# Relative biases loaded from 128 shifted copies in HBM instead of turned by a reversed identity

### Which function is being tuned?

```
h = rms_norm(x) @ w_in                       # columns of A, B, C, D: queries, keys, values
A: stick-breaking attention                  # no bias
B: s = q k / 8 + t5_table[t5_bucket(k_pos - q_pos)]            # window of 128, with sinks
C: s = q k / sqrt(32) + t5_table[t5_bucket(k_pos - q_pos)]     # two softmaxes, p1 - lam * p2
D: s = q k / 8 + rel_table[clip(q_pos - k_pos, -128, 128) + 128]
x = x + concat(A, B, C, D) @ w_out
x = x + (silu(xn @ w_gate) * (xn @ w_up)) @ w_down
y = rms_norm(x)                              # the new keys and values are outputs too
```

### Which lines change?

The strips are stored to HBM as before and then copied there 128 times per mixer, into a scratch tensor of 3 x 128 x 4 x 384 floats (768 KB for each mixer). The bias loads read copy p from element 127 - p on, so they arrive in the final order. The six bias fills (a product and a copy each), `flip` and its setup go; GpSimd's masking of the biases waits for the load itself, two rounds before the mixer's first.

```diff
@@ -157,10 +157,6 @@
     def cached(m):
         yield Fill("cache", m, 0.5)
 
-    def biases(m):
-        for f in range(2):
-            yield Fill("bias", m, 0.9, 0, (f,))
-
     def mixed(big, small):
 
         big, small = list(big), list(small)
...
@@ -209,11 +205,11 @@
     pairs_of_tiles = ((0, 1), (2, 3), (4, 5), (6, 7), (8,))
     stand([*project_first("A"), *values("A", [0])], None)
     stand([*mixed(values("A", range(1, NT)), rows("A", *pairs_of_tiles)),
-           *mixed(project("C"), [*cached("A"), *biases("C")]), *values("C", [0])], "A")
+           *mixed(project("C"), cached("A")), *values("C", [0])], "A")
     stand([*mixed(values("C", range(1, NT)), rows("C", *pairs_of_tiles[:4])),
-           *mixed(project("D"), [*rows("C", (8,)), *cached("C"), *biases("D")]), *values("D", [0])], "C")
+           *mixed(project("D"), [*rows("C", (8,)), *cached("C")]), *values("D", [0])], "C")
     stand([*mixed(values("D", range(1, NT)), rows("D", *pairs_of_tiles[2:4])),
-           *mixed(project("B"), [*rows("D", (8,)), *cached("D"), *biases("B")]),
+           *mixed(project("B"), [*rows("D", (8,)), *cached("D")]),
            *cached("B"), *mixed(values_by_columns("B"), [*rows("B", (7,), (8,)), *values_turned("B", (0, 1, 2))]),
            *values_turned("B", (3, 4, 5), (6, 7, 8))], "D")
     return fills, slabs, place
...
@@ -523,6 +518,8 @@
         raw_loaded = [sem(f"raw_loaded{s}") for s in range(6)]
         y_stored = [sem(f"y_stored{s}") for s in range(4)]
 
+        skewed = nc.dram_tensor("skewed_dram", (3, P, 4, STRIP), F32, kind="Internal").ap()
+
         xp = x_prompt.rearrange("a (j p) d -> (a j) p d", p=P)
         xsm = x_sample.rearrange("a p d -> (a p) d")
 
...
@@ -639,7 +636,8 @@
             def load_hankel(m):
                 g = "BCD".index(m)
                 sp.dma_start(bias[:, BIAS_SLOT[m]],
-                             bass.AP(strips_dram.tensor, g * STRIP, [[1, P], [3 * STRIP, 4], [1, 2 * P]]))\
+                             bass.AP(skewed.tensor, g * P * 4 * STRIP + P - 1,
+                                     [[4 * STRIP - 1, P], [STRIP, 4], [1, 2 * P]]))\
                     .then_inc(hankel_in[m], 16)
 
             def store_rows(n):
...
@@ -681,6 +679,10 @@
             sp.wait_ge(strip_copied, 3)
             sp.dma_start(strips_dram, strips[0:4]).then_inc(strips_out, 16)
             sp.wait_ge(strips_out, 16)
+            for g in range(3):
+                sp.dma_start(skewed[g], bass.AP(strips_dram.tensor, g * STRIP, [[0, P], [3 * STRIP, 4], [1, STRIP]]))\
+                    .then_inc(skewed_out, 16)
+            sp.wait_ge(skewed_out, 48)
             load_hankel("C")
             load_hankel("D")
             load_cache("A")
...
@@ -876,12 +878,6 @@
                         for old in range(nb):
                             mm = pe.transpose(bank(b, P, P, (t * nb + old) * P), k_old[m][:, old, t * P:(t + 1) * P],
                                               ident[:])
-                else:
-                    if m == "C" and f.at == 0:
-                        pe.wait_ge(flip_ready, 2)
-                    pe.wait_ge(hankel_in[m], 16)
-                    src = bias[:, BIAS_SLOT[m], 2 * f.at:2 * f.at + 2].rearrange("p h n -> p (h n)")
-                    mm = pe.matmul(bank(b), flip[:], src, start=True, stop=True)
                 if part == parts - 1:
                     mm.then_inc(fill_ready, 1)
 
...
@@ -1190,9 +1186,6 @@
                 elif f.kind == "cache":
                     dst = k_old[m][:].rearrange("p t n -> p (t n)")
                     ins = act.copy(dst, bank(b, P if m == "B" else 512))
-                else:
-                    dst = bias[:, BIAS_SLOT[m], 2 * f.at:2 * f.at + 2].rearrange("p h n -> p (h n)")
-                    ins = act.copy(dst, bank(b))
                 ins.then_inc(fill_done, 1)
 
             for j in range(NT + 2):
...
@@ -1632,11 +1625,6 @@
             pool.memset(minus_one[:], -1.0).then_inc(ident_ready, 1)
             pool.wait_ge(ident_ready, 4)
 
-            pool.memset(flip[:], 0.0).then_inc(flip_ready, 1)
-            pool.wait_ge(flip_ready, 1)
-            pool.affine_select(out=flip[:], in_=flip[:], compare_op=ALU.not_equal, fill=1.0, base=1 - P,
-                               pattern=[[1, P]], channel_multiplier=1).then_inc(flip_ready, 1)
-
             def inverse_root(j, base, sq, ms, done, place=None):
 
                 n = rows_of(j)
...
@@ -1707,14 +1695,12 @@
 
             for r in range(rounds):
                 for m in "CDB":
-                    n = last_fill("bias", m)
-                    if spot[n][-1][0] + 1 == r:
-
-                        pool.wait_ge(fill_done, n + 1)
+                    if first_pair[m] - 2 == r:
+
+                        pool.wait_ge(hankel_in[m], 16)
                         own = bias[:, BIAS_SLOT[m]]
                         pool.memset(own[0:64, :, P + 64:2 * P], -NEG).then_inc(bias_ready, 1)
                         if m == "B":
-                            pool.wait_ge(inv_ready, inv_count[units_at(r - 1)[-1]])
                             pool.wait_ge(bias_ready, 3)
                             pool.memset(own[64:P, :, 0:64], -NEG).then_inc(bias_ready, 1)
                             pool.wait_ge(bias_ready, 4)
```

More of the change, by code:

```diff
@@ L326, in build @@
         ident = sb("ident", [P, P])
-        flip = sb("flip", [P, P])
         gain_attn = sb("gain_attn", [P, ND])
@@ L455, in build @@
         strips_out = sem("strips_out")
-        flip_ready = sem("flip_ready")
+        skewed_out = sem("skewed_out")
         swap_in = sem("swap_in")
```

### What does the profiler show before the change?

How to read it: one execution, slowest core, us unless ns; L and a number is a source line. 1 busy time by engine, 2 the same in 40 slices (tenths; PEclk the granted TensorE clock), 3 DMA queues, 4 the chain that set the end, 5 groups by cost and what they waited for, 6 DMA issues and landing times.

```text
span 1497.0 us, 23064 instructions
## 1 busy us (share of the span) xinstructions
PE 1450.3 (97%) x8862; PEld 1283.4 (86%) x8862; DVE 690.2 (46%) x1267; ACT 417.2 (28%) x1036; POOL 273.9 (18%) x428
## 2 busy tenths in 40 slices
PE   5999999999999989999999999999999999999996
PEld 4988887787878867778989899999999998989895
DVE  6326754665625245445452525344444434352516
ACT  4223445555546676533101010101000000101013
POOL 6324654443422121225000000000000000000002
PEclk8999999999999999999999999999999999999998
DMA  5321102100021023020411101011111110100003
GB/s 176 111 72 47 29 16 75 42 17 15 15 75 33 28 61 139 4 68 1 141 57 29 56 28 56 28 56 42 42 48 39 53 55 29 56 28 28 0 0 134
DMA packets 90480, 75.91 MB, mean 51 GB/s; under 512 B 5671, under 2 KB 83016, under 8 KB 90396
## 3 DMA queue, kind: packets, MB, share of 16 engines
q1 hardware_dynamic: 90412, 75.00, 16.3%
HBM read 64.06 MB, written 10.77 MB: 50 GB/s over the span
## 4 chain that ended last, share of the span: by engine, by line
PE 92%; DVE 3%; ACT 2%; POOL 1%; issue 1%; DMA 1%; SPq 0%; POOLq 0%; DVEq 0%; ACTq 0%
PE acc L799 26%; PE acc L801 25%; PE acc L800 24%; PE acc L946 6%; PE acc L970 3%; PE acc L1008 3%; PE acc L992 2%; PE acc L814 1%; PE acc L1116 1%; DVE low_z L1438 1%; DVE acc L1441 1%; DMA x_in<-in_x_prompt_dram 1%; PE acc L865 0%; PE acc L884 0%; POOL xlo L1655 0%
## 5 line engine op out<-in xcount | busy, mean ns | idle before, releaser
L799 PE MATMUL acc<-ohi,gu_hi 128*128 128x384 f32 (+1 forms) x1056 | 344.3, 326 | 1.8 <-issue 1.8
L801 PE MATMUL acc<-ohi,gu_lo 128*128 128x384 f32 (+1 forms) x1056 | 344.2, 326 | 0.0
L800 PE MATMUL acc<-olo,gu_hi 128*128 128x384 f32 (+1 forms) x1056 | 344.0, 326 | 0.0
L1318 ACT ACTIVATE silu<-acc 128x384 f32<-128x384 f32 (+1 forms) x66 | 31.2, 473 | 638.6 <-PE acc L801 638.6
L799 PEld LDWEIGHTS acc<-ohi,gu_hi 128*128 128x128 f32 x1056 | 198.2, 188 | 2.7 <-issue 2.2
L800 PEld LDWEIGHTS acc<-olo,gu_hi 128*128 128x128 f32 x1056 | 198.2, 188 | 0.4
L801 PEld LDWEIGHTS acc<-ohi,gu_lo 128*128 128x128 f32 x1056 | 198.2, 188 | 0.0
L1575 DVE TENSOR_TENSOR prod<-acc,silu 128x384 f32<-128x384 f32 (+1 forms) x66 | 35.3, 535 | 336.7 <-ACT silu L1318 336.7
L1595 DVE TENSOR_TENSOR x<-acc,x 128x512 f32<-128x512 f32 x198 | 134.5, 688 | 69.2 <-PE acc L801 64.4
L1646 POOL TENSOR_SCALAR meansq<-sumsq 128x1 f32<-128x1 f32 (+1 forms) x27 | 9.8, 364 | 800.6 <-ACT sq_junk L1144 768.6
L799 PE MATMUL acc<-xhi,win_hi 128*128 128x384 f32 (+1 forms) x384 | 133.4, 347 | 6.7 <-POOL xlo L1655 3.6
(11 more groups left out here) (207 smaller groups left out, 2441.2 us busy)
## 6 DMA issues: line engine op xcount, KB each, us to landing
win_raw<-in_w_in_dram SPq DMA_DIRECT2D x22, 512.0 KB, 3.9
gu_raw<-in_w_gate_dram SPq DMA_DIRECT2D x22, 512.0 KB, 3.9
gu_raw<-in_w_up_dram SPq DMA_DIRECT2D x22, 512.0 KB, 4.7
down_raw<-in_w_down_dram SPq DMA_DIRECT2D x22, 512.0 KB, 4.0
x_in<-in_x_prompt_dram SPq DMA_DIRECT2D x8, 512.0 KB, 6.8
wo_raw<-in_w_out_dram SPq DMA_DIRECT2D x8, 512.0 KB, 4.4
x<-in_x_prompt_dram SPq DMA_DIRECT2D x8, 512.0 KB, 5.5
out_dram<-k_rows SPq DMA_DIRECT2D x10, 256.0 KB, 2.2
```

Source lines behind the costliest of these rows:

```text
L799: pe.matmul(out, a_hi, b_hi, start=first, stop=False)
L800: pe.matmul(out, a_hi, b_lo, start=False, stop=False)
L801: return pe.matmul(out, a_lo, b_hi, start=False, stop=last)
L1318: act.activation(silu[:, q % 2, 0:n], bank(2 * (q % 2), n), ACT.Silu).then_inc(silu_done, 1)
```

### What were the times without the change?

| | |
|---|---|
| Median of 3 runs | 1500.61 us (1497.7 to 1502.89) |
| Span of the profiled execution | 1497.0 us |
| TensorE busy in the span | 1450.3 us (97%) |
| VectorE, ScalarE, GpSimd busy | 690.2, 417.2, 273.9 us |
| TensorE's share of the chain that ended last | 92% |
| Bias loads from HBM | 3 of 512 KB |
| Input projection slabs, 512 KB each | 3.9 us from issue to landing (median of 22) |

### What was predicted before the run?

TensorE was taken to set the pace, busy for nearly the whole attention stage. The sum was 1500.6 - 6.3 (six fills) + 1.5 (1 for the later slab, 0.5 for moved fills) = 1495.8, rounded to 1495.5 us, between 1490 and 1503.

### What happened to the run time?

The kernel needs nearly the same time, 0.22% more.

| | before | after |
|---|---|---|
| Median of 20 runs each | 1497.84 us (1494.58 to 1502.92) | 1502.26 us (1500.91 to 1503.74) |
| Span of the profiled execution | 1497.0 us | 1500.7 us |

The ratio after to before is 1.0022, 95% interval 1.0013 to 1.0031: about 3.3 us slower (0.0022 x 1497.84), where about 5 us faster was forecast (1495.5 us).

The account below looks back on a forecast made before the run.

Parts of the forecast that it names:

- Six products of 1.05 us, 6.3 us in all, off the path that sets the end: Attention stage, TensorE: removing the six small bias fills, 1.05 us each, was to save about 6.3 us.
- A mean loss of one microsecond for the copies in HBM and the later slab: DMA queue near the start: stores and wait send the input projection's slab 6 to 10 us later, costing 1 us.
- Fills that move by a place when six are gone may give back another 0.5 us or so: Attention stage: remaining fills shifting place once the six bias fills go, counted as a loss of 0.5 us or so.

### Why was the prediction wrong?

**The main cause.** The kernel became about 3.3 us slower (ratio 1.0022, 1.0013 to 1.0031) because the planner, with six small fills fewer, moved the large ones. One round of the attention of mixer C (round 33) was left with no piece of the projection. TensorE waited 2.58 us there for VectorE's probabilities, its granted clock fell to 1.2 GHz, and the next round's scores, value products and first half of its fill ran at half speed: from 285 to 297 us the mean clock was 0.58, a shortfall of 12 x 0.42 = 5.0 us. With one half of that fill put back into the empty round, and all else as changed, the kernel took 1495.13 us instead of 1502.26, and the clock stayed full from 285 to 297 us. With the places left alone and the same half computed twice, once as spare work in the empty round, it took 1496.67 us. Work was added there and taken away nowhere, and the next round, which starts at the same time in both traces, took 6.97 us instead of 10.93. So the larger part is the clock. The rest, 1.5 us by the medians and 4.0 by the ratios to the kernel before (0.9992 against 0.9965), is what moving the half gives over computing it twice: the balance of work between the two rounds.

**Six products of 1.05 us, 6.3 us in all, off the path that sets the end: right in sign, somewhat large.** With every other fill kept in its old round and only the six bias fills gone (the copies in HBM stay), the kernel took 1495.07 us, 0.30% less than before (interval 0.18 to 0.42%), that is 4.5 us (2.7 to 6.3), or 0.75 us a product. In the profiled executions it is 2.6 us: the spans are 3.6 us apart (1497.0 and 1493.4), but 1.0 of that was there at about 64 us (the same split at 64.23 and 63.26), ahead of the first bias product. Taken out with all other fills in the rounds that they have after the change, they are worth the same by the ratios: 1.0057 with them and 1.0022 without, 0.35% or 5.3 us. So the products were a cost, and did not serve as padding.

**A mean loss of one microsecond for the copies in HBM and the later slab: not seen.** The queue went on at 49.88 us, 11.2 us later than before (10 to 16 were estimated), and the next slab left 5.6 us later; but TensorE still released its split, at 63.95 us against 64.23 before.

**"Fills that move by a place when six are gone may give back another 0.5 us or so": the step that failed.** The sum counted 0.5 us of loss for this; the places alone cost 0.52% without the products (1.0022 against 0.997) and 0.57% with them (1.0057 against 1), 7.8 and 8.6 us. So the term had the right sign and was too small by a factor of over ten. The prediction took a fill's move as a shift of work along an engine that is always busy. It didn't run the planner's arithmetic for the new list, which shows a round without a fill, and it left the clock out, although in the trace of before it had already fallen once in a like place: mean 0.72 from 273 to 285 us, after round 30, which had no projection fill either, and a wait of 1.22 us.

**What makes up the 7.3 us.** Between the spans of the changed kernel (1500.7 us) and of the one with every other fill in its old round (1493.4 us), the clock accounts for at most 5.3 us: by length times (1 - clock) in the stretches from 273 to 570 us that are not at full clock, 12 x 0.42 + 10 x 0.17 + 12 x 0.14 + 18 x 0.19 = 11.8 us against 12 x 0.27 + 10 x 0.06 + 12 x 0.09 + 18 x 0.09 = 6.5 (with the old places the clock was 0.94 from 530 to 540 us). Another 0.7 us was there at about 64 us (63.95 against 63.26). Part of the rest is in the waits of TensorE for VectorE's probabilities from 220 to 440 us, 5.2 us against 3.3. The changed kernel's waits there (total, times, longest):

```profile
PE acc L966 <- DVE prob_slot L1455: 5.2, 6, 2.6
```

and those with the old places:

```profile
PE acc L971 <- DVE prob_slot L1460: 3.3, 4, 1.3
```

The sum is "at most", since from 540 to 570 us TensorE isn't busy all the time and a slower clock there need not cost its full share.

The Trainium skill, "TensorE: Matmul & The Clock Gate", section "Terms", puts the penalty at about the throttled time times the part of the pulses left out. By that, an estimate, the stretch at 1.2 GHz here (12 x 0.42 / 0.5 = 10.1 us) costs 5.0 us. The traces show 4.0 us (10.93 less 6.97) for the round behind the wait, and part of the stretch lies ahead of that round. Filling the empty round with spare work gave back 5.6 us by the medians and 4.5 us by the ratios, but in its trace the changed kernel's later fall, 10 x 0.17 = 1.7 us from 415 to 425 us, is gone too.

**What stays open.** An empty round doesn't lower the clock each time. When the same half fill was moved one round later in the kernel before, that kernel became 0.13% slower (0.01 to 0.24%) and its clock fell from 285 us on, but its earlier fall near 273 us was absent, though that round was as empty as before. What decides between the two wasn't settled. Nor is the sum of length times (1 - clock) enough there: from 273 to 297 us both executions fall short by 3.4 us, and behind it the one with the moved half is 3.0 us late. The absence of the earlier fall saved only 1.2 us, for TensorE then waited 0.70 and 0.82 us for VectorE in the two rounds behind the empty one, where the kernel before doesn't wait. It wasn't tried whether the kernel before gains from a fill in its own empty round. That falls make its runs spread over 8 us is likely but not shown: in 46 of its runs, timed beside the other kernels, a mean clock of 0.983 to 0.985 went with 1500.6 to 1503.3 us and one of 0.994 to 0.996 with 1494.5 to 1497.9 us, but only one execution was traced.

### What carries over to other kernels?

When a scheduler places filler work by cost, removing an item is a change of the whole schedule: print the places before and after, look for a round that lost its last big piece, and time the removal once with the old places held. A TensorE that is 97% busy over the span can still lose several microseconds where one round has only short products and a wait: here the clock fell and the next round took 10.93 us instead of 6.97. Read the granted clock by stretches of some 10 us, not over the span. Where no useful work can be moved into such a round, even work that is thrown away can pay, as it did here (1496.67 us instead of 1502.26).

### What did the runs show of the hardware?

TensorE's clock went to 1.2 GHz in a round that held only attention products and one wait of 2.58 us, and in the kernel before after a wait of 1.22 us in such a round. With the half fill moved later in the kernel before, a round with the same work and a wait of 1.23 us left it at 2.4 GHz. In the changed kernel the clock stayed low for about 10 us, although TensorE was at work without a wait from 287.57 us on; it was back at 2.4 GHz by 297.07 us, in the middle of the next fill.
